# Two heads' differential logits in one run of 64-row products, with three smaller moves of order

## The edit

1. `scores(u)` is called at even u from 8 only and does two heads, d and d+1: four jobs in four banks, opened together ahead of the first product. The even head keeps `score0` and `score1`; the odd head gets `proj2` (c = 0) and `trans1` (c = 1).
2. To free these two banks, the gate products g0 to g3 and a0 use `proj0` and `proj1` alone, and all transposes W7 to W15 use `trans0`.
3. The transposes of `qr` stand in the middle of the first half of dv0.1, six products later than before.
4. ACT copies the latent values v0.0 and v0.1 ahead of `hi(at + 12)` and no longer behind it.

```diff
--- before.py
+++ after.py
@@ -123,14 +123,18 @@
         put(l, "score1", "dq0.1", "v0.1", "v1.1", "kn0.1")
         for h in range(HEADS):
             put(l, f"score{h % 2}", f"S{h}")
-        for d in range(HEADS):
-            put(l, "score0", f"E{d}.0")
-            put(l, "score1", f"E{d}.1")
         n = 2
-        for name in ("qn1", "dq1", "dv1", "dk1", "g0", "g1", "g2", "g3", "a0"):
+        for name in ("qn1", "dq1", "dv1", "dk1"):
             for t in range(TT):
                 put(l, f"proj{n % 3}", f"{name}.{t}")
                 n += 1
+        for name in ("g0", "g1", "g2", "g3", "a0"):
+            for t in range(TT):
+                put(l, f"proj{1 - t}", f"{name}.{t}")
+        for d in range(0, HEADS, 2):
+            put(l, "score0", f"E{d}.0")
+            put(l, "score1", f"E{d}.1")
+            put(l, "proj2", f"E{d + 1}.0")
         put(l, "proj2", "a1.0")
         put(l, "score0", "a1.1")
         put(l, "score1", "b0.0")
@@ -139,11 +143,14 @@
         put(l, "proj2", "o1.1")
         turned = ["KV", "cqa", "cqb", "KR", "dq0a", "dq0b", "dk0a", "dk0b", "qn0a", "qn0b", "qra", "qrb", "kn0a",
                   "kn0b", "kn1a", "kn1b"]
-        for u in range(2 * HEADS):
-            turned += [f"W{u}"] + {1: ["qn1a", "qn1b"], 3: ["dq1a", "dq1b"], 8: ["dk1a", "dk1b"]}.get(u, [])
-        turned += ["ob0", "ob1", "ob2", "ob3", "m0", "m1", "m2", "m3"]
+        for u in range(HEADS - 1):
+            turned += [f"W{u}"] + {1: ["qn1a", "qn1b"], 3: ["dq1a", "dq1b"]}.get(u, [])
         for n, name in enumerate(turned):
             put(l, f"trans{n % 2}", name)
+        put(l, "trans0", "W7", "W8", "dk1b", *(f"W{u}" for u in range(HEADS + 1, 2 * HEADS)))
+        put(l, "trans1", "E1.1", "dk1a", "E3.1", "E5.1", "E7.1")
+        for n, name in enumerate(("ob0", "ob1", "ob2", "ob3", "m0", "m1", "m2", "m3")):
+            put(l, f"trans{1 - n % 2}", name)
         put(l, "score0", "o0.0")
         put(l, "score1", "o0.1")
         turns(l, "f")
@@ -704,15 +711,14 @@
 
                 def scores(u):
 
-                    d = u - HEADS
-                    pe.wait_ge(operand, nth(OPERANDS, l, f"dk{d // 4}b"))
-                    for c in range(2):
-                        bank, _ = JOBS[l, f"E{d}.{c}"]
-                        o = open_(l, f"E{d}.{c}")
+                    first = u - HEADS
+                    pe.wait_ge(operand, nth(OPERANDS, l, f"dk{first // 4}b"))
+                    pairs = [(d, c, open_(l, f"E{d}.{c}")) for d in (first, first + 1) for c in range(2)]
+                    for d, c, o in pairs:
                         r = slice(64 * c, 64 * c + 64)
                         for q in range(TT):
                             m = mm(o[:, q * T:(q + 1) * T], dqT[r, d, q * P:(q + 1) * P], dkT[r, d], 0, 1)
-                        m.then_inc(full[bank], 1)
+                        m.then_inc(full[JOBS[l, f"E{d}.{c}"][0]], 1)
 
                 def turn_prob(u):
                     if u < HEADS:
@@ -787,8 +793,10 @@
                 proj("dv0", 0, 0)
                 turn_both("qn0")
                 proj("dv0", 1, 0)
+                g = at + PIECES["dv0"][0]
+                product(l, "dv0.1", g, 1, h, 0, 2, 512, first=True)
                 turn_both("qr")
-                proj("dv0", 0, 1)
+                product(l, "dv0.1", g, 1, h, 2, 2, 512, 2 * 512, ends=True)
                 turn_both("kn0")
                 proj("dv0", 1, 1)
                 pair_scores(0)
@@ -806,10 +814,8 @@
 
                 last = 2 * HEADS - 1
                 for u in range(1, last + 1):
-                    if u >= HEADS:
-                        scores(u)
-                    elif u % 2 == 0:
-                        pair_scores(u)
+                    if u % 2 == 0:
+                        scores(u) if u >= HEADS else pair_scores(u)
                     if u == last:
                         pe.wait_ge(oa_ready, l * HEADS + HEADS)
                     half(u, 0)
@@ -1357,8 +1363,8 @@
                 hi(at + 11)
                 roots_of(l, "dk0")
                 squares(l, "qr")
+                mla_values(0)
                 hi(at + 12)
-                mla_values(0)
                 roots_of(l, "qr")
                 mla_values(1)
                 turned_op(l, "dk0", dkT, "dk")
@@ -1857,7 +1863,7 @@
                         o = of(l, f"E{d}.{c}")
                         V.scalar_tensor_tensor(dprob[:, d % 2, c].rearrange("p a b -> p (a b)"),
                                                dist[:].rearrange("p a b -> p (a b)"), slope, o[:], ALU.mult, ALU.add)\
-                            .then_inc(free[f"score{c}"], 1)
+                            .then_inc(free[JOBS[l, f"E{d}.{c}"][0]], 1)
                     dve.drain()
                     n = 4 + 4 * (d % 2)
                     V.tensor_reduce(mx[:, n:n + 4], dprob[:, d % 2].rearrange("p c q t -> p (c q) t"), AX.X, ALU.max)
```

## The program it belongs to

```python
for layer in range(2):
    h = rms_norm(x, attn_norm_g[layer])
    c_q, c_kv, k_rope, dq, dk, dv = jnp.split(h @ w_in[layer], splits, axis=-1)
    o_a = mla_attention(...)      # 8 heads, logits = q_nope k_nope (128 deep) + q_rope k_rope (64 deep)
    o_b = diff_attention(...)     # 8 heads, two softmax maps c = 0, 1 per head, 64 deep each:
                                  #   sc = einsum(q[h, c], k[h, c]) * scale - slope[h] * dist
                                  #   w = softmax(sc)[0] - lam * softmax(sc)[1];  o = w @ v
    g_a, g_b = jnp.split(sigmoid(h @ w_gate[layer]), 2, axis=-1)
    merged = g_a * (o_a @ w_branch_a[layer]) + g_b * (o_b @ w_branch_b[layer])
    x = x + merged @ w_out[layer]
    h = rms_norm(x, ffn_norm_g[layer])
    x = x + (swiglu(h, ...) if layer == 0 else moe_swiglu(h, ...))   # top 2 of 8 experts
```

## Baseline

| | |
|---|---|
| runs | 1740.01 us median of 3 (1739.82 to 1740.38) |
| profiled execution | 1741.65 us, of which 1739.8 us span |
| granted TensorE clock, mean | 0.998 |
| PE busy | 1718.8 us, 99% of the span |
| PEld, DVE, ACT busy | 82%, 80%, 67% |
| chain that ended last | PE 95%, DVE 3%, POOL, issue, DMA and ACT 1% each |

### Its profile

How to read it: one execution, slowest core, us unless ns; L and a number is a source line. 1 busy time by engine, 2 the same in 40 slices (tenths; PEclk the granted TensorE clock), 3 DMA queues, 4 the chain that set the end, 5 groups by cost and what they waited for, 6 DMA issues and landing times.

```text
span 1739.8 us, 23553 instructions
## 1 busy us (share of the span) xinstructions
PE 1718.8 (99%) x8170; PEld 1421.2 (82%) x8170; DVE 1387.3 (80%) x1365; ACT 1172.1 (67%) x1235; POOL 64.5 (4%) x85
## 2 busy tenths in 40 slices
PE   7999999999999999999999999999999999999998
PEld 6887888888888878888888888888888888888886
DVE  6876876544567678779888898888898898988996
ACT  6756775434367567658777777777777777777773
POOL 1200000000012000000000000000000000000000
PEclk9999999999999999999999999999999999999999
DMA  8433355555464334679999999999999999999991
GB/s 291 170 121 137 106 172 184 182 190 192 152 208 160 130 109 145 224 296 394 378 357 387 394 375 373 371 390 375 368 399 370 363 392 379 378 369 391 383 384 42
DMA packets 70600, 486.28 MB, mean 279 GB/s; under 512 B 8192, under 2 KB 8960, under 8 KB 13440
## 3 DMA queue, kind: packets, MB, share of 16 engines
q1 hardware_dynamic: 67216, 475.36, 72.6%
q0 software_dynamic: 2624, 9.44, 1.5%
q10 hardware_dynamic: 688, 0.55, 0.1%
HBM read 479.55 MB, written 5.77 MB: 279 GB/s over the span
## 4 chain that ended last, share of the span: by engine, by line
PE 95%; DVE 3%; POOL 1%; issue 1%; DMA 1%; ACT 1%; DVEq 0%; ACTq 0%; POOLq 0%
PE ps_proj L1011 12%; PE ps_proj L1015 12%; PE ps_proj L1014 12%; PE ps_proj L575 8%; PE ps_proj L578 8%; PE ps_proj L577 8%; PE ps_score L1011 6%; PE ps_score L1014 6%; PE ps_score L1015 6%; PE ps_trans L606 3%; PE ps_score L569 2%; PE ps_score L578 2%; PE ps_score L575 2%; PE ps_score L577 2%; PE ps_ctx L569 2%; PE ps_trans L1047 1%
## 5 line engine op out<-in xcount | busy, mean ns | idle before, releaser
L2320 DVE TENSOR_TENSOR w_raw_r<-w_raw,hi 128x2048 fp32r<-128x2048 f32 x333 | 751.3, 2289 | 100.3 <-ACT hi L1555 86.4
L1555 ACT ACTIVATE hi<-w_raw 128x2048 fp32r<-128x2048 f32 x332 | 632.6, 1918 | 164.8 <-PE ps_score L1011 61.4
L1011 PE MATMUL ps_proj<-hi,he_hi 128*128 128x512 f32 x896 | 355.7, 397 | 0.0
L1015 PE MATMUL ps_proj<-w_raw_r,he_hi 128*128 128x512 f32 x896 | 349.7, 390 | 0.0
L1014 PE MATMUL ps_proj<-hi,he_lo 128*128 128x512 f32 x896 | 349.1, 390 | 0.0
L1677 DVE TENSOR_TENSOR raw_r<-raw,hi 128x2048 fp32r<-128x2048 f32 (+1 forms) x114 | 257.9, 2272 | 35.1 <-ACT hi L1159 27.7
L1159 ACT ACTIVATE hi<-raw 128x2048 fp32r<-128x2048 f32 (+1 forms) x114 | 215.5, 1894 | 88.0 <-PE ps_proj L577 42.4
L1015 PEld LDWEIGHTS ps_proj<-w_raw_r,he_hi 128*128 128x128 f32 x896 | 168.2, 188 | 36.3
L575 PE MATMUL ps_proj<-hi,hT_hi 128*128 128x512 f32 (+2 forms) x496 | 197.6, 398 | 0.0
L1011 PEld LDWEIGHTS ps_proj<-hi,he_hi 128*128 128x128 f32 x896 | 168.3, 188 | 34.3 <-issue 1.4
L1014 PEld LDWEIGHTS ps_proj<-hi,he_lo 128*128 128x128 f32 x896 | 168.5, 188 | 33.0
(11 more groups left out here) (388 smaller groups left out, 1988.6 us busy)
## 6 DMA issues: line engine op xcount, KB each, us to landing
w_raw<-in_w_exp SPq DMA_DIRECT2D x336, 1024.0 KB, 6.9
raw<-in_w_pre SPq DMA_DIRECT2D x110, 1024.0 KB, 4.9
y_rows<-y_sent POOLq DMA_DIRECT2D x7, 512.0 KB, 8.7
raw<-in_w_pre SPq DMA_DIRECT2D x4, 640.0 KB, 6.2
raw<-in_w_pre SPq DMA_DIRECT2D x2, 512.0 KB, 6.2
h_rows<-htok SPq DMA_DIRECT2D x1, 1024.0 KB, 5.8
out_rows<-x_tok SPq DMA_DIRECT2D x4, 256.0 KB, 2.6
x_tok<-in_x_rows ACTq DMA_DIRECT2D x2, 256.0 KB, 6.1
```

The lines of the kernel that those rows point to most:

```text
L1011: m = nc.tensor.matmul(o, a_hi, w_h, start=first, stop=False)
L1015: return nc.tensor.matmul(o, a_hi, w_l, start=False, stop=last)
L1555: A(w_hi[k % HS][:], w_raw[n], ACT.Copy).then_inc(gran_hi, 1)
L2320: V.tensor_tensor(w_low[k % WS], w_raw[k % WS], w_hi[k % HS][:].bitcast(F32), ALU.subtract)\
```

## Forecast, written ahead of the run

The prediction took PE to be the bound. Odd steps 1.0, steps 8 and 9 1.9 and rotary queries 0.35 summed to 3.3 us slower, 1743.3 us; range 1738.0 to 1746.5.

## On the chip

The kernel needs nearly the same time, 0.26% more.

The changed kernel takes 1745.42 us (median of 7 runs, 1743.78 to 1746.81) against 1740.01; the ratio is 1.0026, with a 95% interval of 1.0017 to 1.0036. It is slower, by somewhat more than forecast (1743.3). Run again later, it gave 1745.64 (9 runs) and 1.0025 [1.0015, 1.0035].

A forecast was written before the change was run, and what follows sets the result against it.

The forecast's parts named there:

- Part 1: Merged sessions on PE: a second head adds 0.86 us, each session left out saves 0.43, 3.4 in two layers.
- Part 2: Steps 11, 13, 15: PE waits about 0.6 us for `probT`; each pair loses 0.17, together 1.0 us slower.
- W + 7.34: W is the start of the product with values; `probT`'s end was forecast at W + 7.35 to 7.45.
- Part 3: Steps 8 and 9: a 0.32 us wait at `proj2` and a longer session make dk1b 0.94 late; 1.9 in two layers.
- Part 4: Rotary queries ahead of the loop: layer 0 0.6 us slower, layer 1 0.25 faster, together 0.35 slower.
- that same point: Logits of head 2, layer 1: slack until 578.95 absorbs DVE's shift of about 0.5 us, leaving layer 1 0.25 faster.
- Part 5: Earlier copy of latent values: removes a 0.3 us wait per layer, but gains 0 in layer 0.
- The 0.17: Layer 1, latent values: PE comes 0.17 us sooner, limited by DVE's lead; already counted in Part 4.
- The new waits don't come: Rival, chance 0.12: PE finds everything ready in the loop; 5.9 us faster, 1734.1.
- Only part 2 fails: Rival, chance 0.12: no wait in the odd steps; 0.3 us faster, 1739.7.
- The second head does not overlap: Rival, chance 0.08: a session's second head costs up to 0.86 us more, 6.9 in all, up to 1750.
- The session's cost goes with heads: Rival, chance 0.06: merging saves nothing on PE, but the odd step's wait shrinks too; 1745.0 us.

The follow-up runs named there:

- odd: The changed kernel with ACT's exponentials and probability copy, and DVE's row maxima, done earlier at steps 11, 13 and 15; 1742.11 us, ratio 1.0009.
- all: The changed kernel with `qr` transposes put back, banks opened just before use, exponentials ahead of the copy at step 8, `odd`'s order; 1737.93 us, ratio 0.9985.
- lazy: The changed kernel, but a session opens each bank just ahead of its own products instead of all four first; 1745.89 us, ratio 1.0035.
- u8: `lazy`, but at step 8 ACT takes the exponentials ahead of the copy of head 7's probabilities; 1743.58 us, ratio 1.0019.
- best: `all` with row halves issued in turn, latent values put back behind the split, and ACT's copy ahead of the exponentials at step 9; 1737.74 us, ratio 0.9984.
- orders: The unmerged kernel before, with `odd`'s order and, at step 9, ACT's copy ahead of the exponentials; 1739.49 us, ratio 0.9995.
- front_only: The kernel before with only the moved `qr` transposes and the earlier copies of latent values; 1741.82 us, ratio 1.0007.
- qr_back: The changed kernel with the `qr` transposes put back ahead of the product's first half; 1745.50 us, ratio 1.0027.
- merge_only: The changed kernel with both edits ahead of the loop taken back, leaving the merged sessions; 1745.66 us, ratio 1.0031.

## Looking back

### Why the prediction came out as it did

1745.42 lies within 1738.0 to 1746.5, and 0.4 beyond the forecast's own 1742.0 to 1745.0: the upper part of the range, which caught it, had been put there for other rivals, so that much was luck. The mechanism was as told and its terms were too small: 3.3 us slower by the sum, 5.14 in the traces. Of the 1.8 between, the pairs of steps made 1.0, steps 8 and 9 0.4, the edits ahead of the loop 0.4.

- **Part 1, the session.** 0.86 for the second head was too little by 0.1: the session saves 0.34 per pair in `odd` and `all`. With halves issued in turn it saves 0.43 (15.81 against 16.24), so 0.86 was the price of another order of issue. Six times 0.1 in the pairs and twice in the first sessions are 0.8 of the miss. The eight passes of the earlier trace rows could not show it: in a session of one head the halves run level, and the lag comes with the second head. The Trainium skill (TensorEngine Tiling (Array Packing), Key Properties) says that a change of tiling mode drains the array; the 0.43 us that is saved per session left out would be the price of such an entry and exit here, and no row shows the drain itself.
- **Part 2, the odd step.** The wait came in all six steps, 0.55 to 0.57, at the low end of 0.55 to 0.65, and from the chain as added up: `probT` ends at W + 7.34 (212.46 - 205.12), where I had 7.35 to 7.45. Missing from the sum was the restart of 0.1 behind a wait (sessions start 1.09 behind a values product that had waited, else 0.98); it lies between that product's first and second pass. With it and part 1's 0.1 each pair costs 0.34 instead of 0.17, 2.0 us instead of 1.0. `odd` takes out the wait and gets 0.68 per pair back.
- **Part 3, steps 8 and 9.** 0.36 of wait at `proj2` where I had 0.32, and the chain W7, exponentials, maxima, W8, dk1b passed the delay on as told: 1.15 per layer where I had 0.94. `lazy`, `u8` and `best` take it apart: 0.4, 0.5 and 0.7 per layer of the stretch, of which 0.2 is to be had in the kernel before too (`orders`).
- **Part 4, rotary queries.** Layer 0 +0.57 (`front_only`, predicted 0.6). In layer 1 the step that failed is "In layer 1 that same point has slack": true of head 2's logits, but I had not followed the first logits there, for which `knT` is 0.6 late too, more than the slack they had. The second part is 0.15 slower instead of 0.25 faster.
- **Part 5, latent values.** Nothing in layer 0, as told: PE stands for `proj2` instead. In layer 1 PE stands there too (0.29 in the changed kernel). The 0.17 does show at dv0.0, which in `qr_back` starts 63.53 behind the turn of x and before started 63.70, but PE then waits 0.55 for POOL instead of 0.48, and `qr` is turned as late as before (70.68 behind the turn of x in both).
- **Rivals.** "The new waits don't come" is what `best` built by hand: with them gone merging gives 2.9 us, not 3.4, and of the 2.5 hoped for ahead of the loop nothing came (`front_only` is 0.72 slower). "Only part 2 fails" is out by the six waits. "The second head does not overlap" had the right sign and a small part of its price, 0.1 of 0.86. "The session's cost goes with heads" had the nearest number, 1745.0, and is wrong all the same: a pair of steps takes 15.90 in `odd` against 16.24, with 0.34 saved.

What stays open: why the second pass comes 0.1 later behind a wait, and why the lag of 0.11 comes with the second head only. It wasn't tried to remove the waits ahead of the loop another way.

### What to carry to other kernels

Before a step of the bounding engine is made shorter, add up the chain on the other engines that must fit into it: here PE's odd step fell from 8.13 to 6.84 us, and the way over DVE and ACT back to it stayed at 7.4. Such a change needs its partner, an order on the helpers that does first what the bounding engine waits for. Alone it cost 5.1 us; with the new order of the odd steps it was still 1.0 behind, and only with steps 8 and 9 and the `qr` transposes mended too did it gain (1.4 us in `all`, 3.3 in `best`). And a result put later for one reader (the `qr` transposes) is late for each that stands behind it on the reader's engine: follow all of them to the next product, in each layer apart.

### What the hardware showed besides

The granted clock of PE falls between the layers and the experts' products, in all 13 profiles, and elsewhere only in the last 15 us. PE stands still twice there, 0.49 for `hT` and then 0.99 to 1.09 ahead of a product. In each profile the first stop ends shortly ahead of the fall (0.0 to 2.9 us); the second begins 2.6 to 7.5 us behind the fall and so isn't what starts it. `orders` in slices of 5 us (length; busy us of PE, PEld, DVE, ACT, POOL; granted clock; share of the DMA engines; GB/s):

```profile
760.00:765.00 5.00, 4.51 (x37) 4.07 (x35) 4.23 (x11) 1.42 (x3) 0.00 (x0) 1.00 1.04 439
765.00:770.00 5.00, 5.00 (x33) 4.99 (x33) 4.15 (x20) 4.12 (x8) 1.00 (x5) 0.66 1.01 421
```

and `best`:

```profile
760.00:765.00 5.00, 4.51 (x29) 4.27 (x27) 3.83 (x15) 4.58 (x9) 0.58 (x3) 0.71 1.04 436
765.00:770.00 5.00, 4.00 (x23) 3.88 (x22) 3.61 (x15) 2.35 (x3) 0.39 (x2) 0.50 1.01 419
770.00:775.00 5.00, 5.00 (x33) 4.86 (x32) 2.29 (x6) 1.19 (x3) 0.00 (x0) 0.76 0.14 57
```

2.4 GHz is granted around it, and 0.50 is 1.2 GHz. The slices come to some 3 us at 1.2 GHz in `orders` and some 10 in `best`. What lies behind the layers takes 974.1 to 974.4 us in six profiles, 975.5 to 975.9 in five, and 977.0 in the two with the longest dip (`merge_only` and `best`), with the same work in all. The opening up to the first turn of x varies as well, from 14.9 to 16.6 us. The two make up the spread of single runs, and are why medians of 5 to 11 runs don't rank versions that are 0.5 to 1 us apart while the stretch does. What decides how long the dip lasts stays open.

That an order of issue within one row mode is worth 0.1 us per session, though the row of eight passes reads the same 1.14 us, I had not expected either.
